# Gates and branch products stream 512 weight columns over blocks of 128 tokens, and the merged sum is turned on TensorE

**Profiler page.** How to read it: one execution, slowest core, us unless ns; L and a number is a source line. 1 busy time by engine, 2 the same in 40 slices (tenths; PEclk the granted TensorE clock), 3 DMA queues, 4 the chain that set the end, 5 groups by cost and what they waited for, 6 DMA issues and landing times.

```text
span 1546.2 us, 23855 instructions
## 1 busy us (share of the span) xinstructions
PE 1494.0 (97%) x8970; PEld 1333.0 (86%) x8970; DVE 1100.7 (71%) x964; ACT 905.5 (59%) x867; POOL 35.9 (2%) x49
## 2 busy tenths in 40 slices
PE   6999999899998999999699999999999999999996
PEld 6999999899998999999678888888888888888884
DVE  5565556555445564565488988988888888888986
ACT  5444345543345444434477877777777777777774
POOL 0000000000000000000010000000000000000000
PEclk9999999999999999999799999999999999999998
DMA  7434556466664434554779999999999999999991
GB/s 300 162 139 168 207 171 226 159 225 215 215 215 151 164 137 176 199 186 149 279 268 421 374 399 365 401 366 385 388 367 398 364 394 382 365 401 365 398 350 41
DMA packets 61660, 426.67 MB, mean 276 GB/s; under 512 B 6880, under 2 KB 6880, under 8 KB 12448
## 3 DMA queue, kind: packets, MB, share of 16 engines
q1 hardware_dynamic: 55440, 402.99, 69.2%
q0 software_dynamic: 5872, 21.76, 3.5%
q10 hardware_dynamic: 288, 1.05, 0.2%
HBM read 411.61 MB, written 14.16 MB: 275 GB/s over the span
## 4 chain that ended last, share of the span: by engine, by line
PE 95%; DVE 2%; ACT 1%; issue 1%; DMA 0%; DVEq 0%; SPq 0%; ACTq 0%
PE bank L1230 92%; PE bank L1550 1%; DVE w_lo L336 1%; PE bank L1261 1%; ACT merged L477 1%; PE bank L1504 0%; PE bank L1303 0%; DMA xs<-x 0%; ACT merged L456 0%; DVE xs L746 0%; ACT w_hi L328 0%; DVE route L746 0%; DVE stat L746 0%; DVE h_lo L746 0%; DVE stat L751 0%
## 5 line engine op out<-in xcount | busy, mean ns | idle before, releaser
L336 DVE TENSOR_TENSOR w_lo<-raw,w_hi 128x2048 fp32r<-128x2048 f32 (+1 forms) x407 | 870.1, 2160 | 227.7 <-ACT w_hi L328 227.5
L328 ACT ACTIVATE w_hi<-raw 128x2048 fp32r<-128x2048 f32 (+1 forms) x407 | 721.7, 1809 | 3.2 <-DMA raw<-stream 2.6
L1230 PE MATMUL bank<-h_hi,w_hi 128*128 128x256 f32 x1280 | 365.4, 285 | 0.9 <-DVE h_lo L754 0.9
L1230 PE MATMUL bank<-h_lo,w_hi 128*128 128x256 f32 x1280 | 363.3, 284 | 0.0
L1230 PE MATMUL bank<-h_hi,w_lo 128*128 128x256 f32 x1280 | 363.2, 284 | 0.0
L1230 PE MATMUL bank<-w_hi,pair_hi 128*128 128x512 f32 x792 | 318.3, 402 | 0.0
L1230 PE MATMUL bank<-w_hi,pair_lo 128*128 128x512 f32 x792 | 310.6, 392 | 0.0
L1230 PE MATMUL bank<-w_lo,pair_hi 128*128 128x512 f32 x792 | 309.8, 391 | 0.0
L1230 PEld LDWEIGHTS bank<-h_hi,w_hi 128*128 128x128 f32 x1280 | 246.7, 193 | 2.7 <-issue 2.0
L1230 PEld LDWEIGHTS bank<-h_lo,w_hi 128*128 128x128 f32 x1280 | 246.5, 193 | 0.5
L1230 PEld LDWEIGHTS bank<-h_hi,w_lo 128*128 128x128 f32 x1280 | 246.5, 193 | 0.0
(11 more groups left out here) (156 smaller groups left out, 1237.2 us busy)
## 6 DMA issues: line engine op xcount, KB each, us to landing
raw<-stream SPq DMA_DIRECT2D x383, 1024.0 KB, 4.9
slot_rows<-slot_buf POOLq DMA_DIRECT2D x14, 512.0 KB, 7.0
slot_buf<-slot_rows POOLq DMA_DIRECT2D x7, 512.0 KB, 8.9
y_rows<-merged POOLq DMA_DIRECT2D x7, 512.0 KB, 4.5
weights_small<-layer_weights POOLq DMA_DIRECT2D x2, 768.0 KB, 7.2
xs<-x SPq DMA_DIRECT2D x1, 1024.0 KB, 5.4
weights_small<-gains POOLq DMA_DIRECT2D x2, 512.0 KB, 6.6
out<-merged ACTq DMA_DIRECT2D x2, 512.0 KB, 2.7
```

What stands on the lines that cost most here:

```text
L328: last = nc.scalar.activation(w_hi[:, start:start + cols.stop - cols.start], raw_of(s)[:, cols], ACT.Copy)
L336: last = nc.vector.tensor_tensor(lo_of(s)[:, cols], raw_of(s)[:, cols], w_hi[:, start:start + cols.stop - cols.start].bitcast(F32), ALU.su ...
L1230: return nc.tensor.matmul(dst, lhs_t, rhs, start=start, stop=stop)
```

**Starting point.**

| | before |
|---|---|
| time, median of three runs | 1549.31 us (1549.05 to 1552.02) |
| profiled execution | 1547.68 us, span 1546.2 us, granted clock 0.985 |
| TensorE matmuls busy | 1494.0 us (97%) |
| TensorE weight loads busy | 1333.0 us (86%) |
| VectorE busy | 1100.7 us (71%) |
| ScalarE busy | 905.5 us (59%) |
| chain that ended last | TensorE 95%, VectorE 2%, ScalarE 1% |

**Computes.**

```python
def hybrid_mixer(h, w_in, ..., w_branch, w_out):
    proj = h @ w_in                         # h: (256, 1024)
    q, k, v, cb, cc, cx, p, u, sv, g = jnp.split(proj, splits, axis=-1)   # g: 4 x 1024 columns
    ...                                     # four branches of width 512; attention: 8 heads of 64, 2 kv heads
    up = jnp.einsum('bsnc,ncd->bsnd', branches, w_branch)      # w_branch: (4, 512, 1024)
    gates = jax.nn.sigmoid(g.reshape(b, s, N_BRANCH, D_MODEL))
    merged = jnp.sum(gates * up, axis=2)
    return merged @ w_out                   # w_out: (1024, 1024)

for layer in range(2):
    h = rmsnorm(x, ln_mix_g[layer])
    x = x + hybrid_mixer(h, ...)
    h = rmsnorm(x, ln_ffn_g[layer])
    x = x + (swiglu(h, ...) if layer == 0 else moe_swiglu(h, ...))
return rmsnorm(x, ln_final_g)
```

**Modification.** Gates and branches swap operands: a block of 128 tokens is stationary and 512 weight columns stream, for the gates 256 from each of the two units at once, so both units are awaited and released together and the sigmoids come in a pair. The merged sum then has tokens on the partitions, and is turned by TensorE in 16 transposes per layer through banks 6 and 7, from where ScalarE and VectorE make its high and low parts. In the scores, and in the first part of the values, heads of the two kv groups alternate.

```diff
--- before.py
+++ after.py
@@ -128,7 +128,8 @@
 
         raw_at = next_place()
         raw = sb("raw", [P, RAW2, UNIT])
-        w_lo = [over(f"w_lo{i}", [P, UNIT], F32R, raw_at + 4 * UNIT * i) for i in range(RAW2)]
+        w_lo_mix = over("w_lo_mix", [P, RAW1, UNIT], F32R, raw_at)
+        w_lo_moe = over("w_lo_moe", [P, RAW2 - RAW1, UNIT], F32R, raw_at + 4 * UNIT * RAW1)
         w_hi = sb("w_hi", [P, HI_UNITS * UNIT], F32R)
         xs = sb("xs", [P, TB, D])
         h_hi = sb("h_hi", [P, DC, T], F32R)
@@ -238,6 +239,7 @@
         pooled_ready = sem("pooled_ready")
         pool_done = sem("pool_done")
         gate_used = sem("gate_used")
+        merged_turned = sem("merged_turned")
         merged_hi_ready = sem("merged_hi_ready")
         merged_lo_ready = sem("merged_lo_ready")
 
@@ -299,7 +301,8 @@
             return raw[:, raw_slot(s), :]
 
         def lo_of(s):
-            return w_lo[raw_slot(s)]
+            n = raw_slot(s)
+            return w_lo_mix[:, n, :] if n < RAW1 else w_lo_moe[:, n - RAW1, :]
 
         def hi_half(s, half):
 
@@ -341,6 +344,14 @@
         def moe_unit(i, k):
 
             return UNITS1 + 2 + 3 * (i - 1) + k if i else UNITS1 + k
+
+        def turned_merged(half, b):
+
+            return bank[6 + b][:, :].rearrange("p (k t) -> p k t", k=4)
+
+        def h_block(h, half, b):
+
+            return h[:, 4 * half:4 * half + 4, b * P:(b + 1) * P]
 
         def slab_bank(i):
 
@@ -578,29 +589,34 @@
                 evac(13, t1[:, 0:512], bank[1][:, :])
                 evac(14, t1[:, 512:1024], bank[2][:, :])
                 attention_hi(1)
+                def merged_hi(half):
+
+                    act.wait_ge(merged_turned, TB * layer + half + 1)
+                    for b in range(TB):
+                        last = copy(h_block(h_hi, half, b), turned_merged(half, b))
+                    last.then_inc(merged_hi_ready, 1)
+
                 for turn in range(BRANCHES):
                     for half in range(2):
                         u = PROJ_UNITS + 6 * turn + 3 * half
-                        for q in range(2):
-                            ahead(u0 + u + q)
-                            act.wait_ge(unit_used, u0 + u + q + 1)
-                            n = 16 * layer + 4 * turn + 2 * half + q
+                        ahead(u0 + u)
+                        ahead(u0 + u + 1)
+                        act.wait_ge(unit_used, u0 + u + 2)
+                        for b in range(TB):
+                            n = 16 * layer + 4 * turn + 2 * half + b
                             if n >= 2:
 
                                 act.wait_ge(gate_used, n - 1)
-                            nc.scalar.activation(gate_buf[:, q, :], bank[2 * half + q][:, :],
+                            nc.scalar.activation(gate_buf[:, b, :], bank[2 * half + b][:, :],
                                                  ACT.Sigmoid).then_inc(act_evac, 1)
                         if turn == BRANCHES - 1 and half == 1:
-
-                            act.wait_ge(gate_used, 16 * layer + 14)
-                            copy(h_hi_flat[:, 0:1024], merged_flat[:, 0:1024]).then_inc(merged_hi_ready, 1)
+                            merged_hi(0)
                         ahead(u0 + u + 2)
                         if turn == 1 and half == 0:
                             branch_hi(2, t3)
                         if turn == 2 and half == 0:
                             branch_hi(3, t2)
-                act.wait_ge(gate_used, 16 * layer + 16)
-                copy(h_hi_flat[:, 1024:2048], merged_flat[:, 1024:2048]).then_inc(merged_hi_ready, 1)
+                merged_hi(1)
                 for u in range(MIX_UNITS - OUT_UNITS, MIX_UNITS):
                     if u0 + u + AHEAD < UNITS1:
                         ahead(u0 + u)
@@ -874,6 +890,13 @@
                         acc = pool_b if g % 2 else pool_a
                         last = stt(p[:, g, :], acc[:, g, :], 1.0 / (2 << g), p[:, g, :], ALU.mult, ALU.subtract)
                     last.then_inc(pooled_ready, 1)
+
+                def merged_lo(half):
+
+                    dve.wait_ge(merged_hi_ready, TB * layer + half + 1)
+                    for b in range(TB):
+                        last = low(h_block(h_lo, half, b), turned_merged(half, b), h_block(h_hi, half, b))
+                    last.then_inc(merged_lo_ready, 1)
 
                 norm(2 * layer)
                 if layer == 0:
@@ -943,9 +966,7 @@
                                           vec[:, col:col + 1])
                             last.then_inc(pool_scaled, 1)
                         if turn == BRANCHES - 1 and half == 1:
-                            dve.wait_ge(merged_hi_ready, 2 * layer + 1)
-                            low(h_lo_flat[:, 0:1024], merged_flat[:, 0:1024],
-                                h_hi_flat[:, 0:1024]).then_inc(merged_lo_ready, 1)
+                            merged_lo(0)
                         ahead(u0 + u + 2)
                         if half == 0 and turn in (1, 2):
                             branch_lo(turn + 1, t3 if turn == 1 else t2)
@@ -954,7 +975,7 @@
                         for q in range(2):
                             n = 4 * turn + 2 * half + q
                             dve.wait_ge(act_evac, ACT_EVACS * layer + 9 + n)
-                            dst = merged_flat[:, (2 * half + q) * 512:(2 * half + q) * 512 + 512]
+                            dst = merged_flat[:, q * D + half * 512:q * D + half * 512 + 512]
                             if turn == 0:
                                 tt(dst, bank[4 + q][:, :], gate_buf[:, q, :], ALU.mult).then_inc(gate_used, 1)
                             else:
@@ -962,9 +983,7 @@
 
                                 dve.wait_ge(gate_used, 16 * layer + 4 * (turn - 1) + 2 * half + q + 1)
                                 tt(dst, dst, gate_buf[:, q, :], ALU.add).then_inc(gate_used, 1)
-                dve.wait_ge(merged_hi_ready, 2 * layer + 2)
-                low(h_lo_flat[:, 1024:2048], merged_flat[:, 1024:2048],
-                    h_hi_flat[:, 1024:2048]).then_inc(merged_lo_ready, 1)
+                merged_lo(1)
                 for u in range(MIX_UNITS - OUT_UNITS, MIX_UNITS):
                     if u0 + u + AHEAD < UNITS1:
                         ahead(u0 + u)
@@ -1241,6 +1260,13 @@
                 start += hi_half(s, half)
                 return w_hi[:, start:start + cols.stop - cols.start], lo_of(s)[:, cols]
 
+            def two_units(s, k):
+
+                hi = w_hi[:, hi_half(s, 0):hi_half(s, 0) + 2 * UNIT].rearrange("p (j c) -> p j c", j=2)
+                lo = w_lo_mix[:, raw_slot(s):raw_slot(s) + 2, :]
+                cols = slice(k * T, (k + 1) * T)
+                return hi[:, :, cols], lo[:, :, cols]
+
             def await_split(s, more=0):
                 pe.wait_ge(hi_ready, at(s + 1, more))
                 pe.wait_ge(lo_ready, at(s + 1, more))
@@ -1286,7 +1312,9 @@
 
                     keys = P * (b + 1)
                     per = 512 // keys
-                    for h in range(HEADS):
+                    for n in range(HEADS):
+
+                        h = n // 2 + 4 * (n % 2)
                         half = slice(HD * (h // 4), HD * (h // 4) + HD)
                         last = mm(bank[4 + h // per][:, (h % per) * keys:(h % per + 1) * keys],
                                   q_t[half, h % 4, b * P:(b + 1) * P], k_t[half, 0:keys], True, True)
@@ -1308,9 +1336,11 @@
 
                     pe.wait_ge(probs_t_ready, 3 * layer + part + 1)
                     blocks = 1 if part == 0 else 2
-                    for h in range(HEADS) if part == 0 else range(4 * (part - 1), 4 * part):
-                        half = slice(HD * (h // 4), HD * (h // 4) + HD)
+                    for m in range(HEADS if part == 0 else 4):
                         for kb in range(blocks):
+
+                            h = m // 2 + 4 * (m % 2) if part == 0 else m + 4 * (part - 1)
+                            half = slice(HD * (h // 4), HD * (h // 4) + HD)
                             n = (h if part == 0 else (h % 4) * 2 + kb) * P
                             last = mm(bank[4][half, (h % 4) * P:(h % 4 + 1) * P], v_nat[:, kb, half],
                                       probs_t[:, n:n + P], kb == 0, kb == blocks - 1)
@@ -1371,18 +1401,40 @@
                 dves(5)
                 project(u0 + 14, bank[2][:, :])
                 values(2)
+                def turn_merged(half):
+
+                    pe.wait_ge(gate_used, 16 * layer + 14 + 2 * half)
+                    for b in range(TB):
+                        for kk in range(4):
+                            at_col = b * D + (4 * half + kk) * P
+                            last = nc.tensor.transpose(turned_merged(half, b)[:, kk, :],
+                                                       merged_flat[:, at_col:at_col + P], ident)
+                    last.then_inc(merged_turned, 1)
+
+                def gates(turn, half):
+
```

(38 more changed lines are left out.)

**Estimate beforehand.** The prediction took TensorE, busy for the whole stretch, to bound the kernel where the change acts. Its terms summed as 1549.3 - 14.4 + 3.7 + 1.5 - 3 = 1537 us, range 1531 to 1544.

**Outcome.** New time over old: 0.9922, so faster.

The changed kernel took 1537.95 us (median of 4 runs, 1536.56 to 1538.68), the kernel before 1549.18 us beside it (1548.94 to 1552.02). The ratio is 0.9922, with a 95% interval of 0.991 to 0.9934. By the medians that is 11.2 us faster; their own quotient is 0.9928, which lies in the interval too.

A forecast was written before the change was run, and what follows sets the result against it.

The forecast's parts named there:

- Pitch, not listed duration: Gates and branches: start-to-start distance counts; 17.28 us per half becomes 16.38, saving 14.4 us; listed durations would promise about 200.
- The cost of turning the merged sum: 32 added TensorE transposes at 0.117 us each, 3.7 us in all.
- The split chain behind the two sigmoids: Next gate unit ready 5.4 us after the gates' end, needed at 5.46; allowed 0.1 us per half, 1.5 us.
- The third unit of the output product: Output product: the same close wait as for the next gate unit was said to hold; no separate size given.
- The heads: Alternating heads in two score groups and one value group per layer: up to 5 us from overlap, 3 us taken.
- The other side: Slower kernel, 1555 us: split chain misses each half by about 1 us, two-piece moving operand costs 3 us; chance 0.05.

**Why the prediction was right, and which of its terms were off.**

The cause of the gain is the swap of operands on an engine that was busy throughout: it halves the number of matmuls in gates and branches without changing the columns streamed per multiplication, and each matmul with its weight load has a fixed part. In the traces a matmul over 256 columns starts every 0.120 us and one over 512 every 0.2267 us, so a pair costs 0.240 and its replacement 0.2267. For 1152 replacements that is 15.4 us. With the gates alone put back to pieces of 256 columns, tokens still stationary, the kernel took 1548.44 us against 1537.95 us for the change, 10.5 us more, where the pitch gives 10.2 for 768 matmuls more; that the branch products gain in the same way is taken from the same pitch and was not run by itself. With the heads in their old order and all the rest of the change the kernel took 1541.42 us against 1550.05 before; with the heads alone it took 1545.12 us.

A half below is a group of two gate units and one branch unit; there are 16, eight per layer.

- **Pitch, not listed duration.** Right in kind. The listed durations (0.28 and 0.39 us) promised some 200 us; a half went from 17.28 to 16.67 us. TensorE's listed busy time fell from 1494.0 to 1483.2 us only. The forecast took 0.2275 us for 512 columns, where the traces of both kernels have 0.2267, so the term was 15.4 us and not 14.4.
- **The cost of turning the merged sum.** Forecast 3.7 us for 32 transposes. Measured: each set of eight took 0.79 us to the next matmul, whose own pitch was 0.31 in place of 0.2267, so 0.88 us, 3.5 us for four sets. The rows of TensorE after, the set inside the last gates:

```profile
240.98 1.03 PE L1410 MATMUL bank<-vec,merged 128*128 128x128 f32 x8
241.77 0.48 PE L1249 MATMUL bank<-w_hi,h_hi 128*128 128x512 f32 x1
242.08 0.40 PE L1249 MATMUL bank<-w_lo_mix,h_hi 128*128 128x512 f32 x1
```

- **The split chain behind the two sigmoids: the mis-sized term.** The mechanism was named, and the chain itself came out as worked out: the low part was ready 5.41 us after the start of the branch matmuls (5.4 forecast). What failed is the deadline, "TensorE needs it after 24 x 0.2275 = 5.46", and what was made of it, "I allow 0.1 us per half, 1.5 us". In the trace the weight load of a matmul starts 0.23 us ahead of it (201.35 and 201.58 us for the last one of a half), so the low part was needed 5.2 us after the start of the branch matmuls, and it was 0.20 us late instead of 0.05 early. The load then began 0.23 us after the low part's end, the matmul at 0.26, and the pitch behind it was 0.30. That is 0.31 us at each of 12 starts. With the high part made ahead of the sigmoids the two stages together were 4.15 us shorter and the kernel took 1535.20 us. The third unit of the output product, of which the forecast said that the same holds, lost 0.16 us per layer. So the term was about 4.5 us, and 3 us too small.
- **The heads.** Forecast 3 us of a possible 5, measured 4.0: the three groups went from 6.04 to 4.04 us per layer. (Half of the forecast's own "some 6 us" per layer is 6 us in both layers, not 5; the sum used 3 and does not depend on it.) It made up for part of the term before it. The Trainium skill, in "TensorE: Matmul & The Clock Gate", section "Part 3: Packing small matmuls — row/col tiling", says that matmuls which use different row or column groups of the array run concurrently. The trace agrees in kind: the same 16 instructions took 2.00 us in alternating order and 2.96 in sequence, a third less and not a half. The single starts show both. Alternating, the matmuls start in pairs 0.007 us apart, and a new pair comes every 0.216 us. In sequence they start 0.216 us apart one by one, except around the change from one kv group to the other, where six starts lie 0.11 us apart: the old order had part of the overlap already.
- **The other side.** The case for a slower kernel, a miss of about 1 us per half and a dearer moving operand in two pieces, did not come. The misses were 0.31 us, and the moving operand cut from two units has the same 0.2267 us pitch as one piece (the gate matmuls and the branch matmuls of a half differ in this).

The sum with measured terms: -15.4 + 3.5 + 4.1 + 0.3 - 4.0 = -11.5 us, against 11.2 us measured and 12.2 forecast. That the forecast came within 1 us is in part luck: the swap and the heads brought 1 us each more than reckoned, and the late low part took 3 us more.

One page of the skill would have sized the main term differently. The Trainium skill, in "TensorE: Matmul & The Clock Gate", section "Back-to-back issue gap", gives N / 2.4 + 2.5 ns for the gap between isolated matmuls at 2.4 GHz; as an estimate by that page, one matmul fewer saves 2.5 ns, and the swap about 2.9 us. The trace differs: 120 and 226.7 ns are both 13.3 ns over N / 2.4 in this stream with a weight load per matmul, and the measurement decides.

**What to carry to other kernels.**

Price a change of shape on a full TensorE by the distance from start to start in the timeline; the listed durations overlap, and here they overstated the gain more than tenfold. When a step releases two units at once, follow the chain that refills them with its real durations, and set its deadline at the weight load, which here started 0.23 us ahead of its matmul, and not at the matmul; then look for work in that chain that need not stand behind the release, as the split did not need the sigmoids. Small matmuls that use only half of the array's rows or columns are worth ordering so that neighbours use different halves.

**What the runs showed of the hardware that was not expected.**

- Data can be ready before a matmul's start and still be late: the low part was done 0.03 us ahead of the planned start, but 0.20 us after the weight load was due, and 0.31 us were lost. TensorE's queue passed two more waits one after the other, recorded at 201.82 and 201.93 us, before the load began at 202.01. The table of waits and the busy share (16.60 of 16.67 us) hardly show it; the starts in the timeline do.
- The first projection of a layer does not take the same time in each profiled execution: 23.26 us (layer 0) and 24.34 (layer 1) before, 24.77 and 23.21 after. In the slower ones the matmuls of 256 columns start 0.21 us apart for the first 2.7 to 3.8 us, as at 1.2 GHz, after TensorE had waited for the normalisation. The timeline of TensorE after, in layer 0:

```profile
16.87 0.41 PE L1249 MATMUL bank<-h_lo,w_hi 128*128 128x256 f32 x1
17.08 0.41 PE L1249 MATMUL bank<-h_hi,w_lo_mix 128*128 128x256 f32 x1
```

  In the kernel before, layer 1, the granted clock in the stretch from 484.2 to 486.9 us was 0.50, with the same pitch of 0.21. For the stretch from 16.5 to 20 us of the kernel after, the view of stretches prints 1.00, but that is no reading: the first clock record of this trace is the rise at 20.29 us, and the view counts time without a record as full clock. The pitch of 0.21 ends at 20.28 us. With the heads alone changed it ended at 22.44 us and the first record came at 22.38; with the high part ahead of the sigmoids, at 20.39 and 20.45.
- The spans of the profiled executions differ by 9.8 us and the medians by 11.2. The stretches that the change touches are 11.1 us shorter; those that it does not touch are 1.3 us longer in the trace after: 0.3 us in the two first projections together, 0.7 in the dense mixer, 0.3 in the experts and 0.1 at the start. The dense mixer began with 2.2 us at the slow pitch in place of 0.8. So in the first projections and the dense mixer the difference is how much of them ran at the lower clock; for the other 0.4 us the cause stays open.
